# Fp32 transformer blocks on one core: the mo and z00 projections run between the memory's heads, with Tanh gates

### What is the reference?

```python
proj: cq, ckv, k_rope, mq, mk, mv, mo, gates, z = split(u @ w_in)      # z: 1024 columns, z00 and z01
qk = silu(dwconv(concat(mq, mk)));  mq, mk -> heads;  mq *= 128 ** -0.5
# memory, per head and direction, in one piece in the kernel:
#   qk = (q k^T) * exp(decays);  num = qk v;  den = sum(qk);  h = num / max(|den|, exp(-m))
def combine(a, h, mo, z):
    hm = head_rmsnorm(sigmoid(mo) * merge_heads(h), h_norm, 4)
    return (concatenate([merge_heads(a), hm]) * silu(z)) @ w_out
```

### Which lines change?

The gates take Tanh in place of Sigmoid and Silu where they stand between heads: sigmoid(x) = (1 + tanh(x/2)) / 2. The factor of the mo gate is left to the head norm, whose epsilon becomes 4 EPS; z00 multiplies a_tm by z/2 and by (1 + tanh). The mo and z00 projections become side work, tile by tile on bank 5, taken in steps of three products between the heads' products. A step is one k block of one tile, 8 steps a tile. The scores use three banks instead of four: two scores share one bank. The forget sums move into mq, the running maximum between the convolutions, the transposes of the maximum into mv. The modulation chunks 8 to 11 move with the projections. a_tm is turned inside the second half of z01, h_tm after the first ten steps of out00. Three VectorE instructions before the reciprocal of each head and tile become two. The diff, cut to its core:

```diff
@@ -127,13 +127,13 @@
...
+    tm("z00", "l0_w_in", eo[8], eo[8] + 512)
+    mods(8, 2)
     tm("mo", "l0_w_in", eo[6], eo[7])
-    mods(8, 1)
-    for c in range(2):
-        tm(f"z0{c}", "l0_w_in", eo[8] + 512 * c, eo[8] + 512 * c + 512)
-        mods(9 + c, 1)
+    mods(10, 1)
+    tm("z01", "l0_w_in", eo[8] + 512, eo[9])
+    mods(11, 1)
     tm("out00", "l0_w_out", 0, 512)
...
@@ -158,7 +158,7 @@
...
 
-    ahead = {1: "up0.0", 2: "up0.0", 3: "ple", 5: "mq.1", 6: "mk.1", 7: "mv.1", 8: "mo.1", 9: "z00.1", 10: "z01.1", 11: "out00.1"}
...
@@ -367,6 +367,9 @@
         self.mv, at = self.carve(at, 4, 4, 132)
         self.dec, at = self.carve(at, 2, 512)
         self.selneg = self.arena[0:4, at:at + 4 * P]
+        self.ztanh = self.rtmp[:, :, :].rearrange("p a b -> p (a b)")
...
+    t = K.t
+    for it in tiles:
+        u = te_bank(K, ring.next(), (name, it))
+        for kc in range(2):
+            chunk = f"{name}.{kc}"
+            w = K.halves(chunk)
+            if it == tiles[0]:
+                t.wait_ge(K.sem("weights_lo"), SPLIT_NO[chunk] + 1)
+            for k in range(4):
+                l = [x[:, 4 * kc + k, it * P:(it + 1) * P] for x in K.uT]
+                for j, (x, y) in enumerate(HALVES):
+                    m = t.matmul(u.ps, l[x], w[y][:, k, :], start=(kc + k + j == 0), stop=(kc + k + j == 6))
+                if k == 3 and kc:
+                    m.then_inc(K.full[u.b], 1)
+                    K.freed[chunk] = K.full[u.b], u.full
+                elif k == 3 and it == tiles[-1]:
+                    m.then_inc(*K.w_used.tick())
+                    K.freed[chunk] = K.w_used.now()
+                yield
 
...
     for s_ in range(4):
-        c0 = 0 if s_ < 2 else 256
-        u = te_bank(K, K.ml_st.next(), ("st", h, s_), empties=0)
-        if h and s_ == 0:
-            t.wait_ge(K.sem("ml_weighted"), 8 * h)
-        te_products(K, u.ps[:, c0:512], [(K.mkT[:, h, s_ * P:(s_ + 1) * P], K.mqT[:, h, c0:512])]).then_inc(K.full[u.b], 1)
+        c0, c1 = ML_SCORES[s_]
+        if s_ < 3:
+            u = te_bank(K, K.ml_st.next(), ("st", h, s_), empties=0)
+        m = te_products(K, u.ps[:, c0 % 512:c0 % 512 + c1 - c0], [(K.mkT[:, h, s_ * P:(s_ + 1) * P], K.mqT[:, h, 512 - (c1 - c0):512])])
+        if s_ != 2:
...
 def te_mlstm(K):
     t = K.t
     all_u = lambda _: []
-    te_fm(K, "mq", range(4), all_u, 0, 512, lambda: te_mods(K, 5))
-    te_fm(K, "mk", range(4), all_u, 0, 512, lambda: te_mods(K, 6))
...
+    def forget_sums():
+        te_mods(K, 5)
+        u = te_bank(K, K.gemm.next(), ("gb",))
...
+    te_fm(K, "mq", range(4), all_u, 0, 512, forget_sums)
     for d in range(2):
...
-    te_tm(K, "mv", range(4), all_u, between=lambda: te_mods(K, 7))
-    te_modulation_gates(K, 0, (0, 1))
...
+    te_fm(K, "mk", range(4), all_u, 0, 512, lambda: te_mods(K, 6))
+    mv = te_tm_steps(K, "mv", range(4), all_u)
+    te_fill(mv, 16)
+    te_mods(K, 7)
+    u = te_bank(K, K.turn.next(), ("mrow",))
     mtp = u.ps[:, 0:32].rearrange("p (t d h) -> p t d h", t=4, d=2)
...
-
-    K.ml_dec, K.ml_st, K.ml_out = Ring(0, 1), Ring(2, 3, 4, 5), Ring(6, 7)
+    te_fill(mv, 16)
+    te_modulation_gates(K, 0, (0, 1))
+
+
+    K.ml_dec, K.ml_st, K.ml_out = Ring(0, 1), Ring(2, 3, 4), Ring(6, 7)
+    side = itertools.chain(te_tile_steps(K, "z00", range(4), Ring(5)), te_tile_steps(K, "mo", range(4), Ring(5)))
+    t.wait_ge(K.sem("selneg_in"), 16)
+    te_mlstm_decays(K, 0)
     t.wait_ge(K.sem("silu_done"), 8)
-    te_mlstm_front(K, 0)
+    te_mlstm_scores(K, 0)
+    te_fill(side, 12)
+    te_mods(K, 8)
     for h in range(ML_H):
-        if h + 1 < ML_H:
-            te_mlstm_front(K, h + 1)
+        last = h + 1 == ML_H
+        if not last:
+            te_mlstm_decays(K, h + 1)
         for i in range(4):
...
-    te_tm(K, "mo", range(4), all_u, between=lambda: te_mods(K, 8))
+            te_mlstm_values(K, h, i)
+            if i in (1, 2):
+                te_fill(side, 1)
+        if not last:
+            te_mlstm_scores(K, h + 1)
+            if h != 1:
+                te_mods(K, 9 + h // 2)
+            te_fill(side, 14)
+    te_fill(side, 64)
...
+def te_first_cat(K):
+
+
+    tiles = range(4)
+    z = te_tm_steps(K, "z01", tiles, lambda i: [])
+    te_fill(z, 16)
+    te_mods(K, 11)
+    for i in tiles:
+        te_fill(z, 2)
+        te_turn(K, ("cat", 0, i, 0), K.a_tm[:, i, :], 512, [gated(K, 0, 0, i)])
+    te_fill(z, 8)
+    K.note["z_done", 0] = K.freed["z01.1"]
+    operands = lambda i, w, kk, k: (512, [x[:, kk, i * P:(i + 1) * P] for x in K.uT], [x[:, k, 0:512] for x in w])
+    turned = lambda c: lambda i: [K.turned(("cat", 0, i, c, 0))]
+    out = [te_project_steps(K, f"out0{c}", tiles, turned(0), operands, 2, late=turned(1)) for c in range(2)]
+    te_fill(out[0], 10)
+    for i in tiles:
+        te_turn(K, ("cat", 0, i, 1), K.h_tm[:, i, :], 512, [gated(K, 0, 1, i)])
+        te_fill(out[0], 2 if i < 3 else 0)
+    te_fill(out[0], 16)
+    te_modulation_columns(K, 1)
+    te_fill(out[1], 32)
...
+    ac_after(K, "mv.1")
     ac_mods(K, 8)
-    for i in range(4):
-        u = K.uses[("mo", i)]
-        a.wait_ge(*K.stands(("mo", i)))
-        a.activation(K.probs[:, i, :], u.ps, ACT.Sigmoid).then_inc(K.empty[u.b], 1)
-    ac_after(K, "mo.1")
+    ac_mlstm_weights(K, 0, 0)
+    ac_tanh_z(K, 0)
+    ac_mlstm_weights(K, 0, 1)
+    for h in range(ML_H - 1):
+        ac_mlstm_weights(K, h + 1, 0)
+        ac_side(K, 2 * h + 1)
+        ac_mlstm_weights(K, h + 1, 1)
+        if h != 1:
+            ac_mods(K, 9 + h // 2)
+        ac_side(K, 2 * h + 2)
+    ac_side(K, 7)
+
+
+def ac_side(K, n):
+
+    if n < 4:
+        ac_tanh_z(K, n)
+    else:
+        u = K.uses[("mo", n - 4)]
+        K.a.wait_ge(*K.stands(("mo", n - 4)))
+        K.a.activation(K.motanh[n - 4], u.ps, ACT.Tanh, scale=0.5).then_inc(K.empty[u.b], 1)
+    if n == 2:
+        ac_after(K, "z00.0")
...
+        ac_after(K, "mo.0")
+    if n == 7:
+        ac_after(K, "mo.1")
...
+def ac_tanh_z(K, i):
+    a = K.a
+    a.wait_ge(*K.stands(("z00", i)))
+    if i:
+        a.wait_ge(K.sem("gated_first"), i)
+    a.activation(K.ztanh, K.uses[("z00", i)].ps, ACT.Tanh, scale=0.5).then_inc(K.sem("z_tanh"), 1)
...
+def ac_first_cat(K):
+    a = K.a
+    ac_after(K, "z01.0")
+    ac_mods(K, 11)
+    for i in range(4):
+        ac_hi(K, ("cat", 0, i, 0, 0), K.uT, i * P, 4, 0, [K.freed["z01.0"]] if i == 0 else ())
+    for i in range(4):
+        u = K.uses[("z01", i)]
+        a.wait_ge(*K.stands(("z01", i)))
+        a.wait_ge(K.sem("h_gated"), 1)
+        a.activation(K.probs[:, i, :], u.ps, ACT.Silu).then_inc(K.empty[u.b], 1)
+    ac_after(K, "z01.1")
+    ac_after(K, "out00.0")
+    for i in range(4):
+        ac_hi(K, ("cat", 0, i, 1, 0), [x[:, 4:8, :] for x in K.uT], i * P, 4, 0, [K.note["z_done", 0]] if i == 0 else ())
+    ac_after(K, "out00.1")
...
+    ve_conv(K, "mq", 0)
+    ve_mods(K, 5)
...
+    ve_conv(K, "mq", 1)
+    ve_running_max(K, 0)
+    ve_conv(K, "mk", 0)
+    ve_mods(K, 6)
+    ve_running_max(K, 1)
+    ve_conv(K, "mk", 1)
...
+    for i in range(4):
+        u = K.uses[("mv", i)]
+        v.wait_ge(*K.stands(("mv", i)))
+        v.tensor_copy(K.mv[:, i, :, 0:128], u.ps.rearrange("p (h d) -> p h d", h=4)).then_inc(K.empty[u.b], 1)
+    ve_modulation_gates(K, 0, (0, 1))
     ve_masked(K, 0)
+    ve_after(K, "mv.1")
+    ve_mlstm_weights(K, 0, 0)
+    ve_mlstm_weights(K, 0, 1)
+    ve_times_z(K, 0)
+    ve_mods(K, 8)
+    v.wait_ge(K.sem("gem_exp"), 1)
...
         if h + 1 < ML_H:
...
-    ve_after(K, "mo.0")
-    ve_mods(K, 8)
+            ve_mlstm_head(K, h, i)
+        if h + 1 < ML_H:
+            ve_mlstm_weights(K, h + 1, 0)
+            if h != 1:
+                ve_mods(K, 9 + h // 2)
+            if h < 2:
+                ve_times_z(K, 2 * h + 1)
+            ve_mlstm_weights(K, h + 1, 1)
+            if h == 0:
+                ve_times_z(K, 2)
+                ve_after(K, "z00.0")
+            else:
+                ve_after(K, "z00.1" if h == 1 else "mo.0")
+    ve_after(K, "mo.1")
...
+
         v.wait_ge(*K.taken_out(("mo", i)))
-        v.tensor_tensor(K.h_tm[:, i, :], K.h_tm[:, i, :], K.probs[:, i, :], ALU.mult).then_inc(K.sem("h_gated"), 1)
-    ve_after(K, "mo.1")
+        v.scalar_tensor_tensor(K.h_tm[:, i, :], K.motanh[i], 1.0, K.h_tm[:, i, :], ALU.add, ALU.mult).then_inc(K.sem("h_gated"), 1)
...
+def ve_times_z(K, i):
+
+    v, u, x_ = K.v, K.uses[("z00", i)], K.a_tm[:, i, :]
+    v.wait_ge(K.sem("z_tanh"), i + 1)
+    v.scalar_tensor_tensor(x_, u.ps, 0.5, x_, ALU.mult, ALU.mult).then_inc(K.empty[u.b], 1)
+    v.wait_ge(*K.taken_out(("z00", i)))
+    v.scalar_tensor_tensor(x_, K.ztanh, 1.0, x_, ALU.add, ALU.mult).then_inc(K.sem("gated_first"), 1)
...
+def ve_first_cat(K):
+    v = K.v
+    ve_after(K, "z01.0")
+    ve_mods(K, 11)
+    ve_turn(K, [(("cat", 0, i, 0, 0), i * P, 0, None, None) for i in range(4)], K.uT)
+    for i in (0, 2):
+        v.wait_ge(*K.taken_out(("z01", i)))
```

(163 more changed lines are left out.)

137 lines of the change are left out of this document (41 added, 96 removed).

### Where does the old version spend its time?

How to read it: one execution, slowest core, us unless ns; L and a number is a source line. 1 busy time by engine, 2 the same in 40 slices (tenths; PEclk the granted TensorE clock), 3 DMA queues, 4 the chain that set the end, 5 groups by cost and what they waited for, 6 DMA issues and landing times.

```text
span 1212.5 us, 14755 instructions
## 1 busy us (share of the span) xinstructions
PE 1011.7 (83%) x6042; PEld 820.4 (68%) x6042; DVE 552.1 (46%) x855; ACT 433.3 (36%) x695; POOL 205.8 (17%) x244
## 2 busy tenths in 40 slices
PE   3998758999996839787999976799696897898976
PEld 3886648989985629446787733678484767676865
DVE  3656433444544561125545645433525233564643
ACT  4445333434443363225422033122316226222442
POOL 3500022101101140210010100022224000740001
PEclk8999878999998859998999877899797898999998
DMA  8732154656557122123025220045343131123040
GB/s 295 225 117 84 46 200 161 199 178 198 184 182 227 54 75 70 40 70 104 1 76 187 92 82 1 1 140 173 105 132 93 60 100 55 36 74 133 1 138 35
DMA packets 83782, 134.09 MB, mean 111 GB/s; under 512 B 4841, under 2 KB 42651, under 8 KB 83460
## 3 DMA queue, kind: packets, MB, share of 16 engines
q1 hardware_dynamic: 79520, 120.54, 30.4%
q0 software_dynamic: 3184, 8.08, 2.1%
q10 hardware_dynamic: 1012, 4.53, 1.1%
HBM read 132.04 MB, written 1.10 MB: 110 GB/s over the span
## 4 chain that ended last, share of the span: by engine, by line
PE 67%; DVE 9%; ACT 9%; DMA 8%; issue 4%; POOL 3%; ACTq 0%; POOLq 0%; DVEq 0%
PE banks L503 30%; PE banks L644 8%; PE banks L742 8%; PE banks L761 7%; PE banks L631 4%; ACT w_hi L1036 4%; PE banks L612 3%; DVE w_lo L1461 3%; DMA wraw<-in_l_w_in 3%; PE banks L619 2%; DMA wraw<-in_l_w_mod 2%; PE banks L584 1%; POOL arena L2234 1%; DMA wraw<-in_l_w_out 1%; ACT probs L1060 1%
## 5 line engine op out<-in xcount | busy, mean ns | idle before, releaser
L1461 DVE TENSOR_TENSOR w_lo<-wraw,w_hi 128x2048 fp32r<-128x2048 f32 (+3 forms) x73 | 167.8, 2300 | 272.5 <-ACT w_hi L1036 272.5
L1036 ACT CAST w_hi<-wraw 128x2048 fp32r<-128x2048 f32 (+3 forms) x73 | 135.6, 1859 | 263.1 <-PE banks L503 98.8
L503 PE MATMUL banks<-w_hi,uT_hi 128*128 128x512 f32 (+2 forms) x464 | 184.4, 397 | 8.8 <-DVE w_lo L1461 5.8
L503 PE MATMUL banks<-w_lo,uT_hi 128*128 128x512 f32 (+2 forms) x464 | 181.0, 390 | 0.0
L503 PE MATMUL banks<-w_hi,uT_lo 128*128 128x512 f32 (+2 forms) x464 | 180.7, 389 | 0.0
L503 PEld LDWEIGHTS banks<-w_hi,uT_hi 128*128 128x128 f32 x464 | 90.7, 195 | 27.8 <-issue 11.6
L503 PE MATMUL banks<-uT_hi,w_hi 128*128 128x256 f32 (+1 forms) x264 | 93.7, 355 | 18.0 <-DVE arena L1965 7.0
L503 PEld LDWEIGHTS banks<-w_hi,uT_lo 128*128 128x128 f32 x464 | 90.2, 194 | 17.1
L503 PEld LDWEIGHTS banks<-w_lo,uT_hi 128*128 128x128 f32 x464 | 90.6, 195 | 15.8
L503 PE MATMUL banks<-uT_lo,w_hi 128*128 128x256 f32 (+1 forms) x264 | 89.8, 340 | 0.0
L503 PE MATMUL banks<-uT_hi,w_lo 128*128 128x256 f32 (+1 forms) x264 | 89.7, 340 | 0.0
(11 more groups left out here) (245 smaller groups left out, 1852.4 us busy)
## 6 DMA issues: line engine op xcount, KB each, us to landing
wraw<-in_l_w_in SPq DMA_DIRECT2D x26, 1024.0 KB, 5.1
wraw<-in_l_w_mod SPq DMA_DIRECT2D x21, 1024.0 KB, 5.2
wraw<-in_w_up SPq DMA_DIRECT2D x11, 1024.0 KB, 5.3
wraw<-in_w_down SPq DMA_DIRECT2D x11, 1024.0 KB, 5.1
wraw<-in_l_w_out SPq DMA_DIRECT2D x8, 1024.0 KB, 5.2
wraw<-in_w_in SPq DMA_DIRECT2D x6, 1024.0 KB, 7.7
H<-in_w_up SPq DMA_DIRECT2D x5, 1024.0 KB, 5.3
H<-in_w_down SPq DMA_DIRECT2D x5, 1024.0 KB, 5.0
```

Of the source, the lines that this page charges most:

```text
L503: m = t.matmul(u.ps[:, 0:n], l[x], r[y], start=(kc + k + j == 0), stop=(kc == kparts - 1 and k == kn - 1 and j == 2))
L1036: a.copy(K.halves(name)[0], K.raw(name)).then_inc(K.sem("weights_hi"), 1)
L1461: v.tensor_tensor(lo, K.raw(name), hi.bitcast(F32), ALU.subtract).then_inc(K.sem("weights_lo"), 1)
```

### What were the times without the change?

| | |
|---|---|
| time, median of 3 runs | 1213.62 us (1212.23 to 1216.53) |
| profiled execution, its own time | 1213.77 us |
| its span | 1212.5 us |
| mean granted TensorE clock | 0.902 |
| TensorE (PE) busy | 1011.7 us, 83% |
| VectorE (DVE) busy | 552.1 us, 46% |
| ScalarE (ACT) busy | 433.3 us, 36% |
| GpSimd (POOL) busy | 205.8 us, 17% |

### What did the forecast say?

TensorE was taken to set the pace, with holes, from mq to the output products. Gains of 8.5 (heads), 7 (turns), 4 (gate waits) and 1 (clock), about 20 us, gave 1193 us, range 1181 to 1205.

### Faster or slower?

The kernel now needs 0.76% less time.

The changed kernel took 1204.32 us (median of 4 runs, 1203.38 to 1206.35) against 1215.07 us for the kernel before beside it: ratio 0.9924, 95% interval 0.9906 to 0.9941. It is 10.7 us faster; the forecast was 1193.

The account below looks back on a forecast made before the run.

Parts of the forecast that it names:

- the allowance for new waits: Idle time given back: boundaries about 8 us, z00's buffers and mo.1's split about 5, first boundary 1; at the turns about 4.
- the three holes in TensorE's work: TensorE idle or waiting: 22.6 us in the memory's stage, 11.4 at the turns, 6.0 on ga_ and rowbuf.
- The stage of the heads: Memory's stage, 704 to 781: mo and z00 products fill 22.6 us idle, much given back; 8 to 9 us left.
- tile boundaries on one bank: Filler tiles share one bank, so seven boundaries wait for a tanh or multiply, 1 to 1.5 us each, about 8 us.
- mo's weight split: mo cannot begin before both z00 buffers are free and mo.1 is split, behind VectorE's in-order work: about 5 us.
- 1 at the start: The first filler tile boundary in the memory's stage costs 1 us more.
- a credit of the side products: mo and z00, about 45 us, move into the memory's stage; had nothing stalled, its 22.6 us idle would go.
- The turns moved into z01 and out00: Turning a_tm inside z01 and h_tm inside out00 covers the 11.4 us hole; about 4 us returns, 7 us left.
- The wait behind the split of out00: At the turns, VectorE must split out00.0 before it may empty the turn banks; about 4 us returns.
- The forget sums, running maximum and gates moved: Moved earlier or behind mv, they remove 4 of the 6.0 us of waits on ga_ and rowbuf.
- fewer clock dips: TensorE's clock dips less often after idle: 1 us gained.

### Why was the prediction wrong?

The forecast was 1193 us, about 20 us less; the kernel became 10.7 us faster (1204.32 against 1215.07). The direction was right, and the gain was half of the forecast.

The step that failed is the allowance for new waits. The forecast took the three holes in TensorE's work, 40.0 us (22.6 between the memory's heads, 11.4 at the turns, 6.0 ahead of the gates), and let 20 of them come back: 14, 4 and 2. In the changed kernel 33.5 us came back: 21.0, 7.7 and 4.75. Of these, 31.3 us end with an instruction of VectorE. So from mq to out01, the last output product, TensorE's idle time fell by 7.1 us (42.3 to 35.2) where 20 were forecast. Faster products gave 3.8 us more (TensorE's busy time fell from 266.7 to 262.9 us), where 1 us was forecast; most of that is chance, as the point on the clock shows.

The main cause of these waits is the order of VectorE's program, shown where most of them lie, in the stage from the first decay row to z01 (heads, mo and z00). VectorE stood in weight splits that were needed late, while TensorE wanted a bank that a later instruction of the same queue had to empty; one split that TensorE did need stood too late in the queue. With three splits moved within VectorE's queue, and nothing left out, three waits of 9.9 us in all were gone, the stage took 108.7 us instead of 120.3, and the kernel 1190.66 us, 13.7 less. With the first z tile's multiply moved ahead of half of head 0's weights, a wait of 4.72 us became 1.41 and the kernel took 1199.13 us, 5.2 less.

The gain lies in the same stage (6.4 us) and in the turns with the output (4.0 us). How much of the 6.4 the mo and z00 products between the heads brought is open. With all of them run after the heads instead, the kernel took 1205.58 us (ratio to the kernel before 0.9927, against 0.9924), and the intervals leave about 5 us either way. The stage took 120.5 us in the one trace, the fastest of five executions, with heads 4.6 us shorter than the same code took in another trace. What both traces show is that the heads' holes shrank with nothing put into them: their waits fell from 21.0 us to 8.8 and to 7.3, and the heads without chunks and waits for them from 76.2 us to 56.3 and to 60.7. What did it is among the scores behind the previous head's values, the modulation chunks between the heads and two small VectorE instructions in place of three; these were not taken apart. Some 11 us went back to running mo and z00 as eight tiles on one bank (55 us for 44.4). The prediction did not name this source. With the three splits moved the stage is 108.7 us, clearly under the 120.5 without side products, so they seem to pay once VectorE's order is mended; this is not shown, as the kernel without them kept its own waits behind splits.

Point by point:

- The stage of the heads was to bring 8 to 9 us: the idle time gone, less 8 for tile boundaries on one bank, 5 for mo's weight split and 1 at the start. It brought 6.4. The boundaries after the first took 1.41 us (z00) and 0.69 us (mo), 6.3 together, within what was allowed. The first took 4.72 us instead of 1 to 1.5 plus 1. The mo split took 3.69 us, with half clock behind it. Two waits of 2.65 and 3.58 us for head normalisations queued behind a split were not in the sum at all.
- That sum took all 22.6 us of idle time as a credit of the side products. The runs without them show that much of it goes with no side product, so the credit was given to the wrong cause, at least in part.
- The turns moved into z01 and out00 were to bring 7 us. With them put back behind z01 the kernel took 1211.16 us, 6.8 more, but spread over 9 us. The stage from z01 to out01 took 88.7 us before, 84.7 in the changed kernel, and 81.4 to 84.0 in three others that keep the new turns, so a gain of 4.0 to 7.3: this term may have held. The wait behind the split of out00 was foreseen (4 us) and took 4.8. A second of 2.94 us, at the start of out00's second half, was not.
- The forget sums, running maximum and gates moved were to bring 4 us of 6.0. They brought 0.4 by the changed kernel's trace (93.2 us from mq to the gates, for 93.6) and nothing by the traces of five others with the same code there (95.0 to 96.2), as the waits came back as one of 4.75 us. With seven of the running maximum's eight steps left out the wait was still 3.68 us, so it is mostly the weight split in front of that copy that counts.
- One us was to come from fewer clock dips. Behind new waits products ran at half clock: 12 products took 4.3 us at a granted clock of 0.67 instead of 3.0 behind 4.72 us, and 48 took 13.9 us instead of 11.1 behind 2.94 us. The Trainium skill says in "TensorE: Matmul & The Clock Gate", section "What's actually happening", that the array's clock is gated to 1.2 GHz when idle and that activity releases it; the trace agrees, at 0.42 us from one product to the next behind the long wait against 0.23 later. But the same wait did not cost the same each time: the changed kernel's trace has 3.0 to 3.6 us less busy time from mq to the gates than five others with the same code, so with a first stage like theirs the 3.8 us of faster products would be under 1.
- Tanh beside Exp cost no table load: none stands on the lines of the tanh gates, where the kernel before paid 1.3 us each for loads at its Sigmoid and Silu (one at the Silu of z01 is left). The Trainium skill, "ScalarE: Activation LUTs", section "Table sets: the hidden batching unit", lists both functions in one set; the trace agrees.

What failed was the count of the waits, not the idea that TensorE sets the pace.

### What carries over to other kernels?

When work is put into holes, ask first why the holes are there: here the heads' waits fell from 21.0 us to 8.8 with nothing put into them. Then walk the helper engine's queue at every insertion point. An instruction that waits long for something needed late (a weight split) must not stand ahead of one that frees a bank now; moving three of them brought more (13.7 us) than the change itself (10.7). Count half-clock products behind a wait as a range from none, and compare a stage over several traces before a difference of 3 us in it is read as a gain.

### What did the runs show of the hardware?

What a wait costs in clock is not a fixed number, even for the same wait in the same code. In the kept traces, from mq to out01, 128x512 products ran at full clock behind every wait of 0.69 to 1.71 us. Behind those of 2.19 to 2.94 us they ran at half clock in some cases and not in others, and behind each of 3.68 us and more some or all of the next 12 did. The start of out00's second half, in the changed kernel and in the one with three splits moved:

```profile
873.28 0.77 PE L508 MATMUL banks<-w_hi,uT_hi 128*128 128x512 f32 x1 [2.94 <-DVE uT_lo L1603]
861.69 0.47 PE L508 MATMUL banks<-w_hi,uT_hi 128*128 128x512 f32 x1 [2.94 <-DVE uT_lo L1603]
```

In the 13.9 us behind this wait the granted clock was 0.79, 0.88, 0.89, 0.90, 1.00 and 1.00 in the six kernels that have it. Behind the wait of 2.65 us, 8 value products took 1.28 us in the changed kernel and 1.06, as at full clock, in three others. In the 9 us behind the wait of 4.75 us the clock was 0.81 in the changed kernel and 0.69 in five others. These chances move one stage by 3 us and more. Executions of one kernel differ in the same way: without side products the one of 1197.34 us had a mean granted clock of 0.914 and the one of 1211.52 us had 0.905.
